# Decoder step with mixture of experts: expert output added to the activations in each item, one more weight buffer, SyncE's expert loop written out

## What was changed

The accumulator `yacc` goes. In each item VectorE multiplies the scattered half by the modulation and adds it to `xT`: for the 64 sample tokens with a product into the small buffer `xadd` and an add, for the 256 prompt tokens with one multiply-add per feature block, four in a half. The fold after the last item goes too. The first 2048 columns of `gates` become a twenty-first weight buffer; its first load waits until the routing tables have been read. The loads' waits follow the new ring of 21, and SyncE's loop over six turns of five experts is written out.

```diff
--- before.py
+++ after.py
@@ -46,7 +46,7 @@
 GATE_NORM = 16.0
 CLAMP = 40.0
 NSLOT, SLOT = 12, 2048
-NAHEAD = 8
+NAHEAD = 9
 GRP = P // CAP
 HALF = D // GRP
 LATE0 = 4808
@@ -184,7 +184,7 @@
 IT_SLOTS = 12
 NRING = NSLOT + NAHEAD
 TURNOF = 5
-assert TURNOF * IT_SLOTS % NRING == 0 and (E - 2) % TURNOF == 0
+assert (E - 2) % TURNOF == 0
 SLOT0 = NPRE % NSLOT
 
 
@@ -317,7 +317,7 @@
         posI = take(3 * NI).rearrange("p (a i) -> p a i", a=3)
         wI = take(3 * NI).rearrange("p (a i) -> p a i", a=3)
         bsel = take(CAP // 2).bitcast(BF16)
-        yacc = gates
+        xadd = [tables[:, at:at + GRP * NSEQ * TSQ].rearrange("p (g t) -> p g t", g=GRP) for at in (SLOT, SLOT + GRP * NSEQ * TSQ)]
         h2tok = vtok
 
         sq = [tables[:, 2 * T + E + T * i:2 * T + E + T * i + T] for i in range(3)]
@@ -424,7 +424,9 @@
             return (place * IT_SLOTS + s) % NRING
 
         def weight_buffer(w):
-            return ring[:, (SLOT0 + w) % NSLOT, :] if w < NSLOT else late(w - NSLOT)
+            if w < NSLOT:
+                return ring[:, (SLOT0 + w) % NSLOT, :]
+            return late(w - NSLOT) if w < NRING - 1 else tables[:, 0:SLOT]
 
         def weight_landed(w):
             return slot_landed[(SLOT0 + w) % NSLOT] if w < NSLOT else late_landed[w - NSLOT]
@@ -531,10 +533,10 @@
 
                 e, before_last, last = expert_at(at), last_item(at - 2), last_item(at - 1)
                 for s in range(IT_SLOTS):
-                    if s < DC:
-                        wait_read(s + 4, before_last)
+                    if s <= DC:
+                        wait_read(s + 3, before_last)
                     else:
-                        wait_read(s - DC, last)
+                        wait_read(s - DC - 1, last)
                     load(e, s, place)
 
             def expert_at(place):
@@ -560,12 +562,13 @@
                 load(1, s, 1)
             wait_taken(sp, TURN["place"])
             last = last_item(0)
-            for s in range(DC, IT_SLOTS):
-                wait_read(s - DC, last)
+            wait_taken(sp, TURN["tile2"])
+            load(1, DC, 1)
+            for s in range(DC + 1, IT_SLOTS):
+                wait_read(s - DC - 1, last)
                 load(1, s, 1)
-            with sp.Fori(0, (E - 2) // TURNOF) as turn:
-                for x in range(TURNOF):
-                    fetch(turn * TURNOF + (2 + x), 2 + x)
+            for place in range(2, E):
+                fetch(place, place)
             for x in range(4):
                 sp.wait_ge(y_ready, x + 1)
                 sp.dma_start(a["yT"][:, 2 * x:2 * x + 2, :], xT[:, 2 * x:2 * x + 2, :]).then_inc(y_out, 16)
@@ -1785,7 +1788,24 @@
                 STT(posI[0:tn, p, :], frow[0:tn, 0, :], float(CAP), b[0:tn, 0:X], ALU.mult, ALU.add)
                 TS(wI[0:tn, p, :], b[0:tn, X:2 * X], 1.0, None, ALU.mult).then_inc(taken["v"], 1)
             dve.wait_ge(taken["v"], taken_count(len(TURNS) - 1))
-            nc.vector.memset(yacc[:, :, :], 0.0).then_inc(summed, 1)
+            dve.wait_ge(x_updated, DC)
+            nc.vector.memset(xadd[0], 0.0).then_inc(summed, 1)
+
+            def every_other(ap, at, x):
+                return ap[:, at:at + DC, :].rearrange("p (g x) t -> p g x t", x=2)[:, :, x, :]
+
+            def add_to_x(b4, x):
+
+                TT(xadd[x].rearrange("p g (b t) -> p g b t", t=TSQ), b4[:, :, TP:T].rearrange("p g (b t) -> p g b t", t=TSQ),
+                   every_other(modT, 40, x)[:, :, 1:NROW].unsqueeze(3).broadcast_to([P, GRP, NSEQ, TSQ]), ALU.mult)\
+                    .then_inc(S.sem, 1)
+                S.n += 1
+                for g in range(GRP):
+                    f = 2 * g + x
+                    STT(xT[:, f, 0:TP], b4[:, g, 0:TP], modT[:, 40 + f, 0:1], xT[:, f, 0:TP], ALU.mult, ALU.add)
+                dve.wait_ge(S.sem, S.base + S.n)
+                rest = every_other(xT, 0, x)[:, :, TP:T]
+                return TT(rest, rest, xadd[x], ALU.add)
 
 
             def col(tab, p, j):
@@ -1803,8 +1823,7 @@
 
             def add_scattered(i, x):
                 dve.wait_ge(scattered, i * 2 + (x + 1))
-                acc = yacc[:, :, :].rearrange("p (g x) t -> p g x t", x=2)[:, :, x, :]
-                TT(acc, acc, upper[:, :, 0:T], ALU.add).then_inc(summed, 1)
+                add_to_x(upper, x).then_inc(summed, 1)
 
             def item(i):
                 dve.wait_ge(gathered, i + 1)
@@ -1822,7 +1841,7 @@
                 select_bias(i + 1)
                 add_scattered(i, 1)
 
-            PER_ITEM = 2
+            PER_ITEM = 4
             n0 = S.n
             count = dve.value_load(itemtab[0:1, E:E + 1], min_val=E, max_val=NI - 1)
             with dve.Fori(0, count) as i:
@@ -1833,25 +1852,16 @@
 
             dve.wait_ge(summed, count * 2 + 1)
 
-            def samples(ap):
-                return ap.rearrange("p c (b t) -> p c b t", t=TSQ)
-
-            step(TT(samples(yacc[:, :, TP:T]), samples(yacc[:, :, TP:T]),
-                    modT[:, 40:48, 1:NROW].unsqueeze(3).broadcast_to([P, DC, NSEQ, TSQ]), ALU.mult))
-            for f in range(DC):
-                STT(xT[:, f, 0:TP], yacc[:, f, 0:TP], modT[:, 40 + f, 0:1], xT[:, f, 0:TP], ALU.mult, ALU.add)
-            step(TT(xT[:, :, TP:T], xT[:, :, TP:T], yacc[:, :, TP:T], ALU.add))
             for x in range(2):
                 dve.wait_ge(scattered, count * 2 + (1 + x))
                 b4 = (upper, lower)[x]
-
-                def odd(ap, at):
-                    return ap[:, at:at + 8, :].rearrange("p (g x) t -> p g x t", x=2)[:, :, x, :]
-
-                step(TT(odd(yacc, 0)[:, :, TP:T].rearrange("p g (b t) -> p g b t", t=TSQ),
-                        b4[:, :, TP:T].rearrange("p g (b t) -> p g b t", t=TSQ),
-                        odd(modT, 40)[:, :, 1:NROW].unsqueeze(3).broadcast_to([P, GRP, NSEQ, TSQ]), ALU.mult))
-                TT(odd(xT, 0)[:, :, TP:T], odd(xT, 0)[:, :, TP:T], odd(yacc, 0)[:, :, TP:T], ALU.add)
+                TT(xadd[x].rearrange("p g (b t) -> p g b t", t=TSQ), b4[:, :, TP:T].rearrange("p g (b t) -> p g b t", t=TSQ),
+                   every_other(modT, 40, x)[:, :, 1:NROW].unsqueeze(3).broadcast_to([P, GRP, NSEQ, TSQ]), ALU.mult)\
+                    .then_inc(S.sem, 1)
+                S.n += 1
+                dve.wait_ge(S.sem, S.base + S.n)
+                rest = every_other(xT, 0, x)[:, :, TP:T]
+                TT(rest, rest, xadd[x], ALU.add)
                 for g in range(GRP):
                     f = 2 * g + x
                     STT(xT[:, f, 0:TP], b4[:, g, 0:TP], modT[:, 40 + f, 0:1], xT[:, f, 0:TP], ALU.mult, ALU.add)\
```

## The computation

```python
def _moe(h, r_w, r_b, w_gu, b_gu, w_dn, b_dn):
    logits = (h @ r_w + r_b).astype(jnp.float32)
    top_v, top_i = lax.top_k(logits, TOP_K)
    top_w = jax.nn.softmax(top_v, axis=-1)
    combine = jnp.sum(jax.nn.one_hot(top_i, N_EXPERTS, dtype=jnp.float32) * top_w[..., None], axis=-2)
    out = jnp.zeros(h.shape[:-1] + (D_MODEL,), h.dtype)
    for e in range(N_EXPERTS):
        gu = h @ w_gu[e] + b_gu[e]
        gate = jnp.minimum(gu[..., :D_FF], SWIGLU_LIMIT)
        up = jnp.clip(gu[..., D_FF:], -SWIGLU_LIMIT, SWIGLU_LIMIT)
        act = (up + 1.0) * (gate * jax.nn.sigmoid(SWIGLU_ALPHA * gate))
        out = out + combine[..., e:e + 1] * (act @ w_dn[e] + b_dn[e])
    return out

def _trunk_layer(x, c, ...):
    ...
    x = x + gt1 * (merged @ w_out)
    h2 = _rmsnorm(x, n2) * (1.0 + sc2) + sh2
    x = x + gt2 * _moe(h2, r_w, r_b, w_gu, b_gu, w_dn, b_dn)
    return x, s_h_new, s_g_new
```

## The kernel as it stood

| what | value |
|---|---|
| median of 3 runs | 1338.38 us (1336.35 to 1340.59) |
| the profiled execution's own time | 1338.86 us |
| its span in the profile | 1337.0 us |
| PE busy | 1237.9 us (93%) |
| DVE busy | 511.3 us (38%) |
| ACT busy | 280.6 us (21%) |
| DMA moved | 471.49 MB, mean 353 GB/s |
| `L1807`, the add into `yacc` | 112 times, 1488 ns each |

### One profiled run, no edit

How to read it: one execution, slowest core, us unless ns; L and a number is a source line. 1 busy time by engine, 2 the same in 40 slices (tenths; PEclk the granted TensorE clock), 3 DMA queues, 4 the chain that set the end, 5 groups by cost and what they waited for, 6 DMA issues and landing times.

```text
span 1337.0 us, 29557 instructions
## 1 busy us (share of the span) xinstructions
PE 1237.9 (93%) x12027; PEld 583.3 (44%) x12027; DVE 511.3 (38%) x1191; ACT 280.6 (21%) x539; POOL 22.7 (2%) x38
## 2 busy tenths in 40 slices
PE   5999999999989999999988797979999999999996
PEld 3645567667544344333423232423444343434442
DVE  3153344443654343333423132413444333334445
ACT  1130114110132222222212121212222222222222
POOL 0000110011000000000000000000000000000000
PEclk8999999999969999999999897989999999999998
DMA  9988362234299989998999999999999999999995
GB/s 374 376 346 316 106 237 82 106 148 153 87 380 414 421 348 420 407 420 369 420 421 421 421 421 420 422 420 421 421 422 421 421 421 421 420 421 403 415 417 205
DMA packets 72423, 471.49 MB, mean 353 GB/s; under 512 B 8016, under 2 KB 8160, under 8 KB 21056
## 3 DMA queue, kind: packets, MB, share of 16 engines
q1 hardware_dynamic: 69632, 462.53, 84.1%
q0 software_dynamic: 2432, 7.75, 2.0%
q10 hardware_dynamic: 288, 0.11, 0.0%
HBM read 465.52 MB, written 4.85 MB: 352 GB/s over the span
## 4 chain that ended last, share of the span: by engine, by line
PE 79%; DMA 9%; SPq 6%; DVE 2%; issue 2%; ACT 2%; DVEq 0%
PE bank L1045 25%; PE bank L1065 14%; PE bank L751 10%; SPq L519 6%; PE bank L1019 5%; PE bank L1005 5%; DMA ring<-in_exp_w_dn 4%; PE bank L700 3%; PE bank L885 3%; PE bank L749 2%; DMA ring<-in_exp_w_gu 2%; PE bank L928 2%; PE bank L1026 2%; DMA arena<-in_exp_w_dn 2%; PE bank L1054 2%
## 5 line engine op out<-in xcount | busy, mean ns | idle before, releaser
L1045 PE MATMUL bank<-ring,arena 128*32 128x512 f32 x2176 | 257.6, 618 | 18.3 <-DMA ring<-in_exp_w_gu 18.1
L1813 DVE TENSOR_SCALAR arena<-bank 128x256 f32<-128x256 f32 x56 | 23.8, 425 | 499.5 <-PE bank L1045 499.5
L1807 DVE TENSOR_TENSOR gates<-gates,bank 128x1280 f32<-128x1280 f32 x112 | 166.6, 1488 | 89.3 <-PE bank L1019 89.3
L1045 PE MATMUL bank<-arena 128*32 128x512 f32 x1408 | 161.6, 600 | 10.4 <-DMA arena<-in_exp_w_gu 10.4
L1065 PE MATMUL bank<-ring,arena 128*32 128x256 f32 x2240 | 142.7, 384 | 12.9 <-ACT arena L1332 8.9
L1045 PEld LDWEIGHTS bank<-ring,arena 128*32 128x32 f32 x2176 | 70.4, 112 | 181.5 <-issue 137.8
L751 PE MATMUL bank<-arena,ring 128*128 128x320 f32 (+1 forms) x464 | 130.0, 436 | 0.0
L1329 ACT ACTIVATE arena<-arena 128x256 f32<-128x256 f32 x56 | 23.4, 417 | 399.5 <-DVE arena L1813 399.5
L751 PEld LDWEIGHTS bank<-arena,ring 128*128 128x128 f32 (+1 forms) x464 | 85.0, 187 | 43.7 <-issue 10.7
L1045 PEld LDWEIGHTS bank<-arena 128*32 128x32 f32 x1408 | 44.8, 110 | 111.9 <-issue 85.3
L1019 PE MATMUL bank<-arena 32*128 32x320 f32 x904 | 92.9, 480 | 0.6 <-ACT arena L1336 0.6
(11 more groups left out here) (304 smaller groups left out, 1003.4 us busy)
## 6 DMA issues: line engine op xcount, KB each, us to landing
ring<-in_exp_w_gu SPq DMA_DIRECT2D x152, 1024.0 KB, 25.3
arena<-in_exp_w_gu SPq DMA_DIRECT2D x104, 1024.0 KB, 25.9
ring<-in_exp_w_dn SPq DMA_DIRECT2D x80, 1024.0 KB, 19.6
arena<-in_exp_w_dn SPq DMA_DIRECT2D x48, 1024.0 KB, 20.3
ring<-in_ada_w SPq DMA_DIRECT2D x24, 1024.0 KB, 19.3
ring<-in_w_in SPq DMA_DIRECT2D x18, 1024.0 KB, 11.6
ring<-in_w_out SPq DMA_DIRECT2D x4, 1024.0 KB, 7.4
ring<-in_w_in SPq DMA_DIRECT2D x4, 528.0 KB, 11.6
```

The lines of the kernel that those rows point to most:

```text
L1045: last = mm(out[part(g), :, :], h2g[:, chunk(k)], w[:, :, columns(g)], start=False, stop=(k == DC - 1), tile_position=(0, CAP * g))
L1807: TT(acc, acc, upper[:, :, 0:T], ALU.add).then_inc(summed, 1)
```

## On the chip

| | before | after |
|---|---|---|
| median | 1336.76 us (19 runs) | 1335.05 us (19 runs, 1332.14 to 1338.40) |
| span of the profiled execution | 1337.0 us | 1330.5 us |
| VectorE busy | 511.3 us (38%) | 598.7 us (45%) |
| VectorE instructions | 1191 | 1741 |

What follows compares the result with a forecast made beforehand. TensorE was taken to set the pace until about 620 us, with loads waiting for buffers, then full DMA to the end. Sum: 1338.4 - 2.5 (buffer) - 1.1 (fold) = 1334.8 us, range 1331.0 to 1339.5.

Steps and rivals of the forecast that it cites:

- The buffer: Weight ring: the twenty-first buffer lets one more 1.05 MB load be done when the last buffer shortage ends, 2.5 us gained.
- the last shortage of buffers: Loads waiting for a free buffer at 600 to 630 us: 14% of 30 us, 4 us, long enough for the gain.
- the DMA-bound stretch behind it: From about 630 us to the end DMA runs full, passing the 2.5 us on to all that follows.
- The fold: At the end: the accumulator's fold holds the last adds until 1322.84, scatter over by about 1321.7; removing it gains 1.1 us.
- The longer adds: Each half item's add grows from 1.49 to 2.4 us and just fits before TensorE's next scatter, with 0.24 us for release.
- the counter-case: Add misses scatter by 0.2 us in some 40 TensorE-bound items, 8 us lost, 1343 us; slower by over 0.3%: 0.15.
- SyncE's loop: Load issue: the written-out SyncE loop issues loads far ahead, so nothing was counted for it.

## Review

### Why the prediction was right in its direction and main cause, and off in two sizes

Measured: 2.9 us faster (ratio 0.9978, 0.9969 to 0.9987; 1.7 us by the medians), forecast 3.6 us. That the forecast time of 1334.8 us lies within 0.3 us of the measured median of 1335.05 is luck: it was counted from 1338.4, the median of three runs, and the median of 19 runs of the same kernel is 1336.76, so a starting point that was too high covered a gain that was forecast too large. The main cause is the twenty-first weight buffer. With it alone taken back, and the new adds and the written-out loop kept, the kernel took 1338.02 us, ratio 1.0001 (0.9992 to 1.0010) to the kernel before: the whole gain was gone.

- **The buffer, forecast 2.5 us.** The forecast was that one more load is done when the last shortage of buffers ends, and that the DMA-bound stretch behind it hands this on. The traces show this step where it happens, if items are timed by VectorE's first clamp in each: item 20, the first to wait for weights, came 27.15 us after item 19 before and 24.76 after, 2.4 us earlier. By the ratios of the kernels with 21 and 20 buffers the buffer is worth 3.1 us with an uncertainty of about 1.7, and 2.5 lies inside. The DMA engines moved 421 GB/s in the bound stretches. The Trainium skill, "DMA: Bandwidth & Descriptors", section "Measured (HBM→SBUF, 128 partitions, SWDGE, issued from GpSimd)", has 425 GB/s for 16 MB on a single core; the trace comes close to it, with 421 for several loads of 1 MB under way at once.
- **What lay behind item 20.** The forecast handed the 2.4 us on unchanged to the end. For the weights this holds, and by a little more: the last DMA traffic came 920.73 us after item 1 before and 917.77 after, 3.0 us earlier. TensorE did not go that straight. From item 20 to 38 the two kernels took the same (0.1 us apart). Item 39 cost the changed kernel 1.7 us more, and item 49 another 0.3, because TensorE's granted clock was lower there. Near the end the kernel before waited 1.3 us for its last down weights; in the changed kernel they had come earlier and TensorE was late, so it waited for none. The last scatter started 2.0 us earlier than before, counted from item 1, and the span from item 1 to the end is 936.02 us against 938.73, 2.7 us less.
- **The fold, forecast 1.1 us, measured 0.65.** The forecast said that the last scatter is over by about 1321.7 us. It starts at 1321.24 and its eight matmuls take 0.82, so it is over at 1322.06. The add then came at 1322.84, 1.60 us after the scatter's start; without the fold it comes 0.96 us after it. This shows in the traces of the tail only: with 20 buffers, the new adds and no fold, the kernel's time was that of the kernel before (ratio 1.0001), and 0.65 us is less than the runs can tell apart.
- **The longer adds, forecast to fit.** They do: each takes 2.32 us (forecast 2.4) and the period of an item that TensorE bounds is 15.30 us in both kernels. The forecast put the room left at about 0.1 us: it took 0.24 us for a release, which is what lies between VectorE's last step on an activation and TensorE's flip of it (1297.43 and 1297.67 us in the kernel before). The room at this wait is 0.34 us: with one more multiply-add (0.41 us) in one add per item, the period grew by only 0.07 us, and the scatter started 0.05 us after the add's end. So the counter-case, in which the add misses the scatter by 0.2 us in each of some 40 items and 8 us are lost, was farther off than the forecast's margin made it look, though not by much: the kernel with that longer add was 5 us (0.37%) slower than the changed one, of which its trace puts 2.8 us down to the add and 1.8 to a lower clock at one item.
- **SyncE's loop, counted as nothing.** With the loop written out alone, the kernel before took 1339.64 us, ratio 1.0017 (1.0005 to 1.0030); the trace from the first item to the end is as long as before to 0.01 us. It was no part of the gain. A small cost cannot be excluded, and if there is one, the buffer and the removed fold together are worth more than the 2.9 us that were measured.

The terms as measured in the traces, 2.4 for the buffer and 0.65 for the fold, sum to 3.1 us, inside the interval of 1.7 to 4.1. The interval is wide: it would hold the forecast 3.6 as well, and it does not check the two terms one by one.

### What to carry to other kernels

Here one more buffer in a prefetch ring was worth one load's DMA time, and not one for each shortage of buffers: the stretch with the shortages was bound by compute, and a DMA-bound stretch followed. With fewer buffers this rule broke, as compute ran dry inside its own stretch: with 18 buffers instead of 20 the loss was 18.5 us by the medians (1356.54 less 1338.02), far more than two loads of 2.5 us. Before comparing two traces whose spans differ by more than their medians, find the first instruction of the changed stage and count from there. A wait that is gone need not have gone by the change alone: ask whether the engine that waited has come later. And measure the room ahead of a wait by making the work before it longer, since the release seen at one wait (0.24 us) may not be that of another (0.05 us).

### What the runs showed of the hardware

- TensorE pauses 2.7 us ahead of the first item of each turn of five experts, six times in a run, and waits for nothing that the profile shows. TensorE's waits after the change have it as a line of its own:

```profile
PE bank L1042 <- issue: 15.9, 6, 2.8
```

  The Trainium skill, "Runtime: NRT & Kernel Launch", section "Instruction fetch mechanics", says that a taken branch out of the current window forces a fetch before execution goes on. The pause lies at a change of loop, but so does each step from expert to expert inside a turn, where items follow at 15.30 us without a pause. A turn also begins with TensorE reading six loop bounds. No run here took the branch or the reads away, so which of them costs the 2.7 us stays open.
- The same pause does not always have the same price. Ahead of item 39 it lasted 2.7 us in both kernels. The stretch behind it (busy time, then granted clock, DMA share, GB/s), before:

```profile
1039.30:1046.60 7.30, 7.30 (x76) 2.42 (x79) 0.00 (x0) 0.00 (x0) 0.00 (x0) 1.00 1.01 420
```

  and after:

```profile
1032.95:1041.95 9.00, 9.00 (x73) 2.78 (x77) 0.00 (x0) 0.00 (x0) 0.00 (x0) 0.81 1.01 421
```

  The mean granted clock over the eight chunks of matmuls was 1.00 (the 2.4 GHz level) in one and 0.81 in the other, where it stood at 0.50 (1.2 GHz) for the 2 us from 1034.9, and it cost 1.7 us. Ahead of this stretch the clock was at 1.00 in both. Whether this was chance or came with the twenty-first buffer, one profile of each kernel cannot tell: the kernel with the longer add also lost it at item 39 (19.97 us after item 38), and the kernels with 20 and 18 buffers and the one with the loop alone did not (18.25, 18.20, 18.20). At item 22 the split was another: 17.58 us before, and 19.27 with only SyncE's loop written out.
- The granted clock differs from execution to execution where the kernels do the same. Forty matmuls of 128x320 near 22 us took 13.73 us before and 11.04 after (12.47 with 20 buffers, 13.61 with the loop alone), and the granted clock of the first 60 us was 0.91 and 1.00. Such differences are as large as the effect of the change, so one pair of profiles could not have settled it.
